# Rescheduling the S5 jobs, the conv diagonals and the decay matrices inside the mixer of a hybrid decoder layer

### What does this kernel compute?

```python
x += 0.5 * swiglu(rmsnorm(x))
u, z, xbc, dt = split(rmsnorm(x) @ w_in)
# S5: 32 groups x 16 channels, a 64-dim complex diagonal state each
y5 = s5_scan(u)                       # y = Re(C s) + D u, s_t = abar s_(t-1) + bbar u_t
v  = gelu(y5)
o5 = v * sigmoid(v @ w_glu + b_glu)
# SSD: 24 heads x 64, 4 groups of B/C, state 128, chunks of 128
xs, bm, cm = split(silu(conv_b + sum(conv_w[k] * xbc[:, k:k+l] for k in range(4))))
decay  = exp(where(mask, acum[i] - acum[j], -inf))
y_diag = (cm bm^T * decay) @ (xs * dt)
h      = h * exp(acum[last]) + bm^T @ (dstate * xs * dt)
y      = y_diag + exp(acum) * (cm @ h) ;  ys = (y + D xs) * silu(z)
o_ssd  = rmsnorm_per_group(ys)
x += concat(o5, o_ssd) @ w_out
x += 0.5 * swiglu(rmsnorm(x)) ; out = rmsnorm(x)
```

### What does the change do?

1. The phase table E gets two buffers (T3 is gone, its product is written into E itself), and U, Bq and E of job i are loaded as soon as job i - 2 has been evacuated.
2. The gelu writes into V, which lies on Yb, instead of U; some gelus stand at another place of the unit (gelu_at). The evacuation of the next "sy" waits for the store of v. s5_in is one unit earlier.
3. The conv diagonals of groups 1 to 3 are made by GpSimd ahead of the SSD part (diag_scr_pool), stored to DRAM and loaded back at s = 13.
4. v is loaded back into four freed buffers at K = 61 instead of 64, and the GLU jobs stand at K = 64 to 67 instead of 66 to 69; two of the four loads of om come after the GLU.
5. The differences and exponentials of a unit are made one unit sooner, and the L/R table of a tile is loaded sooner.
6. The order of stores and loads ahead of the SSD part is new: kt_scr, Tz and the S5 state come later, and the first "raw" evacuation waits for the stores of the diagonals, not of the kernel table.

```diff
@@ -236,7 +237,8 @@
     Bblk = Q.rearrange("p i c l h -> p i c (l h)")
     Cblk = cv.get([128, 16, 2, 128], BF16)
     assert cv.off == 80896
-    kbuf = [Carver(o_).get([128, 4, 128], BF16) for o_ in (51200, 52224, 108480, 25600, 26624, 27648, 103808, 104832)]
+    kbuf = [Carver(o_).get([128, 4, 128], BF16) for o_ in (80896, 31712, 108480, 25600, 26624, 27648, 103808, 104832)]
+    stg = [Carver(51200 + 1024 * k).get([128, 4, 128], BF16) for k in range(3)]
     cv = Carver(69632, 81920)
     Ec4, Es4 = [cv.get([128, 4, 256], F32) for _ in range(2)]
     ef = [cv.get([128, 4, 64], F32) for _ in range(4)]
...
     cv = Carver(84928, 94144)
-    T1, T2, T3 = [cv.get([128, 2, 256], F32) for _ in range(3)]
-    E = cv.get([128, 2, 256], F32)
+    T1, T2 = [cv.get([128, 2, 256], F32) for _ in range(2)]
+    E = [cv.get([128, 2, 256], F32) for _ in range(2)]
     fin = [cv.get([128, 16, 16], F32)]
     cv = Carver(97216, 106432)
     Yb = cv.get([128, 2, 272], F32)
+    V = Carver(97216).get([128, 2, 272], BF16)
     U = [cv.get([128, 2, NB], BF16) for _ in range(2)]
     st0 = cv.get([128, 2, 16, 16], F32)
     hist = cv.get([128, 2, 272], BF16)
...
-    vch = hflat[:, 4 * NT:4 * NT + 8192].rearrange("p (k j b) -> p k j b", k=4, j=8)
-    vsm = hflat[:, 4 * NT + 8192:8 * NT].rearrange("p (k j b) -> p k j b", k=4, j=4)
+    vch = [Carver(o_).get([128, 8, 256], BF16) for o_ in (84928, 89024, 97216, 101312)]
+    vsm = Carver(93120, 94144).get([128, 4, 4, 16], BF16)
 
     cv = Carver(0, 32768)
     wout = cv.get([128, 16, 1024], BF16)
...
         if s == 0:
-            return [K]
-        return [[K, K + 1], [K + 1, K + 2], [], []][(s - 1) % 4]
+            return [K + 1]
+        return [[K + 1, K + 2], [K + 2], [], []][(s - 1) % 4]
+
+    def diff_last(K):
+        s = K % 17
+        return K + 1 if s and s % 4 == 0 and K + 1 < NK_ else None
 
     def s5_in(i):
-        return 3 + 7 * i // 2
+        return 2 + 7 * i // 2
 
     def s5_out(i):
-        return s5_in(i) + (3 if i % 2 else 4)
+        return s5_in(i) + 4
+
+    def gelu_at(i):
+        K = s5_out(i) + 1
+        s = K % 17
+        if s and (s - 1) % 4 == 1:
+            return K + 1, 0
+        return K, 1 if s and (s - 1) % 4 == 3 else 0
 
     jobs = []
...
-            add_jobs((K_, 3), *[("glu", 0, n_ // 4, n_ % 4) for n_ in range(n0_, n1_)])
+        if 64 <= K_ < 68:
+            add_jobs((K_, 3), *[("glu", 0, n_ // 4, n_ % 4) for n_ in range(5 * (K_ - 64), 5 * (K_ - 63))])
         if K_ < NK_ and s_:
             add_jobs((K_, 3), ("smp", g_, 0, 16 * g_ + s_ - 1))
...
+        sp.dma_start(out=b_scr, in_=Bblk).then_inc(sem("bst"), 16)
         for scr, t, last in ((asc, PA, "PA2"), (vsc, PV, "PV2")):
+            if last == "PV2":
+                u_out_sp()
             sp.wait_ge(sem("d_act"), D_ACT[last])
             for k in range(5):
...
-    def diag_pool(g, ccs):
+    def diag_pool(ccs):
         for cc in ccs:
             for k in range(4):
-                pool.tensor_scalar(out=diag[:, cc, k, :], in0=ident, scalar1=cwb[:, g, cc, k:k + 1], scalar2=None, op0=ALU.mult).then_inc(sem("diag"), 1)
+                pool.tensor_scalar(out=diag[:, cc, k, :], in0=ident, scalar1=cwb[:, 0, cc, k:k + 1], scalar2=None, op0=ALU.mult).then_inc(sem("diag"), 1)
+
+    def diag_scr_pool():
+        pool.wait_ge(sem("c_id"), 32)
+        for n in range(15):
+            g, cc = 1 + n // 5, n % 5
+            for k in range(4):
+                i = pool.tensor_scalar(out=stg[n % 3][:, k, :], in0=ident, scalar1=cwb[:, g, cc, k:k + 1], scalar2=None, op0=ALU.mult)
+            i.then_inc(sem("dgw"), 1)
+            pool.wait_ge(sem("dgw"), n + 1)
+            if n:
+                pool.wait_ge(sem("dgst"), 16 * n)
+            pool.dma_start(out=dg_scr[g - 1, :, cc], in_=stg[n % 3].rearrange("p a b -> p (a b)")).then_inc(sem("dgst"), 16)
 
...
@@ -802,22 +831,21 @@
 
     def load_u_sp(i):
         if i >= 2:
-            sp.wait_ge(sem("v_out"), 32 * (i - 1))
-            wait_full(sp, "sy", 0, 1, i - 2)
+            wait_evac(sp, "sy", 0, 1, i - 2)
         for q in range(2):
             g = 2 * i + q
             sp.dma_start(out=U[i % 2][:, q, :], in_=u_scr[16 * g:16 * g + 16].rearrange("c j b -> j c b")).then_inc(sem("ul%d" % (i % 2)), 16)
         sp.dma_start(out=Bq[i % 2], in_=b_scr[:, i]).then_inc(sem("bl%d" % (i % 2)), 16)
 
     def load_e_sp(i):
-        if i:
-            sp.wait_ge(sem("rem"), i)
-        sp.dma_start(out=E, in_=e_scr[:, i]).then_inc(sem("el"), 16)
+        if i >= 2:
+            sp.wait_ge(sem("hist"), i - 1)
+        sp.dma_start(out=E[i % 2], in_=e_scr[:, i]).then_inc(sem("el%d" % (i % 2)), 16)
 
     def store_v_sp(i):
         sp.wait_ge(sem("gelu"), i + 1)
         for q in range(2):
-            sp.dma_start(out=v_scr[:, 2 * i + q], in_=U[i % 2][:, q, 0:272]).then_inc(sem("v_out"), 16)
+            sp.dma_start(out=v_scr[:, 2 * i + q], in_=V[:, q]).then_inc(sem("v_out"), 16)
 
     def store_om_sp(g, tt):
...
@@ -825,41 +853,60 @@
 
     def s5_slot_sp(K):
         for i in range(16):
-            if K == s5_out(i) + 2:
+            if K == gelu_at(i)[0] + 1:
                 store_v_sp(i)
-        for i in range(1, 16):
-            if K == s5_in(i) - 1 and i >= 2:
+        for i in range(2, 16):
+            if K == s5_out(i - 2) + 1:
                 load_u_sp(i)
-            if K == s5_in(i):
+            if K == s5_out(i - 2):
                 load_e_sp(i)
-        if K == 61:
+        if K == 3:
+            sp.wait_ge(sem("pz"), 2)
+            sp.wait_ge(sem("kst"), 128)
+            for j in range(8):
+                sp.dma_start(out=Tz[16 * j:16 * j + 16, :, 16 * j:128], in_=kt_scr[:, :, 0:128 - 16 * j]).then_inc(sem("tz"), 16)
+        if K == 60:
             sp.wait_ge(sem("fin"), 16)
             sp.wait_ge(sem("hist"), 16)
             sp.dma_start(out=s5p_d, in_=plast).then_inc(sem("st_s5"), 16)
             for c in range(2):
                 sp.dma_start(out=s5s_d[:, c], in_=fin[c]).then_inc(sem("st_s5"), 16)
-        if K == 62:
+        if K == 61:
             sp.wait_ge(sem("st_s5"), 48)
             sp.wait_ge(sem("v_out"), 512)
+            wait_evac(sp, "sy", 0, 1, 15)
+            for kt in range(4):
+                sp.dma_start(out=vch[kt], in_=v_scr[:, 8 * kt:8 * kt + 8, :, 0:256].rearrange("j g c b -> (g c) j b")).then_inc(sem("v_in"), 16)
+            for kt in range(4):
+                sp.dma_start(out=vsm[:, kt], in_=v_scr[0:4, 8 * kt:8 * kt + 8, :, 256:272].rearrange("j g c b -> (g c) j b")).then_inc(sem("v_in"), 16)
             sp.wait_ge(sem("omst"), 192)
-            for t in range(4):
+            for t in range(2):
                 sp.dma_start(out=om[t][:, 0:9, :], in_=om_scr[:, t]).then_inc(sem("omin%d" % t), 16)
-        if K == 64:
-            wait_full(sp, "z", 3, 4, 2)
-            for kt in range(4):
-                sp.dma_start(out=vch[:, kt], in_=v_scr[:, 8 * kt:8 * kt + 8, :, 0:256].rearrange("j g c b -> (g c) j b")).then_inc(sem("v_in"), 16)
-                sp.dma_start(out=vsm[:, kt], in_=v_scr[0:4, 8 * kt:8 * kt + 8, :, 256:272].rearrange("j g c b -> (g c) j b")).then_inc(sem("v_in"), 16)
 
     def ssd_first_sp():
         sp.wait_ge(sem("dst"), 240)
         load_rl_sp(0)
+        for b in range(8):
+            sp.wait_ge(sem("ktab"), b + 1)
+            g0 = 8 * (b // 2) + b % 2
+            sp.dma_start(out=kt_scr[:, g0:g0 + 7:2, :], in_=kbuf[b][0:16]).then_inc(sem("kst"), 16)
         sp.wait_ge(sem("xspill"), 144)
+        load_er_sp(0)
+        load_hs_sp(0)
+        load_rl_sp(1)
+        load_hs_sp(1)
+        sp.wait_ge(sem("u_out"), 64)
...
+        sp.wait_ge(sem("bst"), 16)
+        sp.wait_ge(sem("es"), 128)
+        load_u_sp(0)
+        load_e_sp(0)
+        load_u_sp(1)
+        load_e_sp(1)
         for q in range(2):
...
-                if s == 0 and g:
-                    load_rl_sp(tau + 1)
+                if s == 15 and g < 3:
+                    load_rl_sp(tau + 2)
             if K and (K - 1) % 17:
                 store_hs_sp(16 * ((K - 1) // 17) + (K - 1) % 17 - 1)
             if K < NK_ and s:
...
+            if s == 13 and g < 3:
+                wait_full(sp, "conv", g, 4, 4)
+                sp.dma_start(out=diag.rearrange("p a b c -> p a (b c)"), in_=dg_scr[g]).then_inc(sem("dgl"), 16)
             if s == 2 and g < 3:
                 sp.wait_ge(sem("cx"), g + 1)
                 sp.dma_start(out=conv0s, in_=conv0_d[:, g + 1]).then_inc(sem("c_conv0"), 16)
...
@@ -941,10 +991,14 @@
                 if g < 3 and s == 12:
                     pool.wait_ge(sem("c_conv0"), 16 * (g + 2))
                     pool.tensor_copy(out=raw_s[:, :, :, 0:3], in_=conv0s.rearrange("p c (b k) -> p c b k", b=16)).then_inc(sem("cx"), 1)
-                if g < 3 and s in (13, 14):
-                    if s == 13:
-                        wait_full(pool, "conv", g, 4, 4)
-                    diag_pool(g + 1, range(0, 3) if s == 13 else range(3, 5))
```

(145 more changed lines are left out.)

### What did one profiled run look like?

The page is one execution under the profiler, slowest core; times in us unless marked ns, Lnnn a source line. Parts: engine busy times, 40 slices in busy tenths (PEclk is TensorE's granted clock), DMA queues, the critical chain, the costliest instruction groups (busy, mean ns, idle before and its releaser), DMA issues.

```text
span 1978.4 us, 32086 instructions; the slowest of 8 cores (1962.9 to 1978.4 us)
## 1 busy us (share of the span) xinstructions
PE 1722.5 (87%) x10193; PEld 860.3 (43%) x10193; DVE 957.0 (48%) x1788; ACT 667.2 (34%) x1125; POOL 564.1 (29%) x792
## 2 busy tenths in 40 slices
PE   5999999999974977788688788848999999999997
PEld 1454564644541333333233333313445555645545
DVE  3653333345520768676658657644235432323345
ACT  3421111134332465465455455523112111111234
POOL 1685010076031445445535644321001000100000
PEclk9999999999987989799889888968999999999999
DMA  8803460022525633633533344576205050400012
GB/s 191 169 22 73 67 94 3 1 41 74 117 53 128 121 88 71 138 87 85 122 78 85 92 98 92 112 179 205 43 1 97 7 91 1 83 14 1 20 59 99
DMA packets 127372, 158.24 MB, mean 80 GB/s; under 512 B 21756, under 2 KB 98396, under 8 KB 125020
## 3 DMA queue, kind: packets, MB, share of 16 engines
q1 hardware_dynamic: 103948, 102.53, 19.7%
q0 software_dynamic: 23264, 53.67, 15.8%
HBM read 158.77 MB, written 46.86 MB: 104 GB/s over the span
## 4 chain that ended last, share of the span: by engine, by line
PE 71%; DVE 7%; issue 6%; DMA 5%; ACT 5%; SPq 3%; POOL 2%; DVEq 0%; ACTq 0%; POOLq 0%
PE ps L400 16%; PE ps L434 15%; PE ps L427 15%; PE ps L1031 9%; PE ps L1534 6%; PE ps L1044 3%; DMA arena<-b_scr 2%; DMA x<-xT 2%; PE ps L329 2%; PE ps L1764 2%; DVE h L337 1%; DVE ps L1375 1%; PE ps L1101 1%; POOL arena L772 1%; PE ps L1142 1%
## 5 line engine op out<-in xcount | busy, mean ns | idle before, releaser
L427 PE MATMUL ps<-h,arena 128*128 128x464 bf16 (+1 forms) x1760 | 354.0, 343 | 10.3 <-DVE h L337 7.6
L490 DVE TENSOR_TENSOR arena<-ps,arena 128x464 bf16<-128x464 f32 (+1 forms) x220 | 131.3, 597 | 461.4 <-PE ps L434 384.1
L434 PE MATMUL ps<-h,arena 128*128 128x464 bf16 (+1 forms) x1760 | 351.6, 343 | 0.0
L458 ACT ACTIVATE arena<-ps 128x464 f32<-128x464 f32 (+1 forms) x220 | 114.6, 522 | 641.5 <-PE ps L427 627.1
L400 PE MATMUL ps<-arena 128*128 128x464 bf16 (+1 forms) x1760 | 322.9, 342 | 3.1 <-DVE arena L490 2.0
L1031 PE MATMUL ps<-h,arena 128*128 128x512 bf16 (+1 forms) x1280 | 286.6, 377 | 42.0 <-ACT arena L1204 24.9
L474 DVE SCALAR_TENSOR_TENSOR x<-ps,x 128x464 f32<-128x464 f32 (+1 forms) x320 | 190.7, 598 | 118.5 <-PE ps L400 111.5
L427 PEld LDWEIGHTS ps<-h,arena 128*128 128x128 bf16 x1760 | 172.1, 98 | 158.0 <-issue 17.6
L400 PEld LDWEIGHTS ps<-arena 128*128 128x128 bf16 x1760 | 171.5, 98 | 147.6 <-issue 7.2
L434 PEld LDWEIGHTS ps<-h,arena 128*128 128x128 bf16 x1760 | 172.4, 98 | 142.4 <-issue 1.6
L1031 PEld LDWEIGHTS ps<-h,arena 128*128 128x128 bf16 x1280 | 114.4, 107 | 179.5 <-issue 97.7
(11 more groups left out here) (260 smaller groups left out, 2009.6 us busy)
## 6 DMA issues: line engine op xcount, KB each, us to landing
x<-esc SPq DMA_DIRECT2D x32, 384.0 KB, 6.0
x<-ssd SPq DMA_DIRECT2D x64, 192.0 KB, 3.2
ssds<-x SPq DMA_DIRECT2D x64, 192.0 KB, 2.1
arena<-ffn_wg POOLq DMA_DIRECT2D x22, 512.0 KB, 12.4
arena<-ffn_wu POOLq DMA_DIRECT2D x22, 512.0 KB, 14.2
arena<-ffn_wd POOLq DMA_DIRECT2D x22, 512.0 KB, 23.2
arena<-w_ssd POOLq DMA_DIRECT2D x8, 1024.0 KB, 14.5
x<-x_scr SPq DMA_DIRECT2D x8, 1024.0 KB, 16.0
```

What stands on the lines that cost most here:

```text
L427: mm = pe.matmul(pg[:, :w], wg_s(b, fc)[:, kc * 128:(kc + 1) * 128], h[:, kc, t0:t0 + w], start=(kc == 0), stop=(kc == 7))
L434: mm = pe.matmul(pu[:, :w], wu_s(b, fc)[:, kc * 128:(kc + 1) * 128], h[:, kc, t0:t0 + w], start=(kc == 0), stop=(kc == 7))
L458: act.activation(out=sg[n % 2][:, :w], in_=ps[n % 2][:, :w], func=AF.Silu).then_inc(sem("sgd"), 1)
L490: dve.tensor_tensor(out=actb[T % 2][:, fc, :w], in0=ps[2 + n % 2][:, :w], in1=sg[n % 2][:, :w], op=ALU.mult).then_inc(sem("prod"), 1)
```

### How long did it take before?

| | before |
|---|---|
| median of 3 runs, us | 1976.94 (1975.47 to 2122.77) |
| profiled execution, us | 1979.46 (span of its slowest core 1978.4) |
| TensorE matmul busy, whole span | 1722.5 us, 87% |
| TensorE busy, 530 to 620 us | 52.38 of 90 us, clock 0.79 |
| TensorE busy, 620 to 1356 us | 564.03 of 736 us, clock 0.85 |
| VectorE / ScalarE / GpSimd busy, 620 to 1356 us | 482.08 / 378.91 / 335.48 us |
| VectorE waits for E in the SSD part | 23.9 us in 3 waits |
| ScalarE table loads there | 67, of 1283 ns |
| chain that ended last | TensorE 71%, VectorE 7%, issue 6%, DMA 5%, ScalarE 5% |

### Did it help?

Faster: a run takes 1.1% less time than it did.

The changed kernel takes 1954.49 us (median of 4 runs, 1950.34 to 2023.56) against 1976.2 us before: ratio 0.9886, 95% interval 0.9862 to 0.9911. That is 21.7 us, where 63 were forecast. The execution of 2023.56 us is of a slower state, with a granted clock of 0.90 to 0.91 on four cores; the ratios leave such executions out, and the other three have a median of 1953.14 us.

What follows compares the result with a forecast made beforehand. TensorE was taken to bound the kernel, with the holes in it to win: 15 + 22 + 6 + 8 + 6 + 6 = 63 us, so 1977 - 63 = 1914 us, 1886 to 1948 us in 8 of 10 cases.

Steps and rivals of the forecast that it cites:

- the wait for the kernel-table stores: Start of the SSD part: TensorE's 24.9 us stand at the first raw tile goes; 22 us counted as won.
- the late memset: Start of the SSD part: GpSimd's diagonals delay the memset freeing the first evacuation of u; 7 us lost.
- the 55 estimated: GpSimd ahead of the SSD part: 60 diagonals with 15 issues and waits take 55 us.
- the 42 forecast: GpSimd ahead of the SSD part: 60 diagonals at 0.7 us each take 42 us.
- an idle time of 48.3 us: GpSimd's idle time, into which the forecast put an estimated 55 us of diagonals, issues and waits.
- B and U loads: Units: waits of 24.5 us nearly vanish, since gelu and its store no longer hold U; 22 us won.
- the second phase table: Units: VectorE's 23.9 us for the single table showed on TensorE only as short bank waits; 6 us won.
- the decay matrices: Units: of 25.8 us waiting for decay exponentials, 11.7 us near the end stay; one unit of lead wins 8 us.
- fewer switches to the gelu: Units: bank waits behind the normalisation, 26.3 us, come from table loads and order; fewer switches win 6 us.
- the GLU's wait for v: End of the units: this 12.7 us wait goes; net 6 us won.
- the burst of loads: Before the GLU: it stays, and sigmoid switches fall among the last units, leaving net 6 us of 12.7 us.
- The forecast's way to a slower kernel: GpSimd's serial stores take over 100 us, push the u stage 50 us; earlier loads win only some 40 us: 1987 us.

Runs made afterwards that it cites:

- three edits: Changed kernel with seven diagonal stores after the u-stage memsets, weight loads of groups 1 and 2 three units later, two om reloads at K = 65: 1904.55 us.
- the third edit: Changed kernel with the first two reloads of om issued at K = 65 instead of right behind v at K = 61: 1935.03 us.

### Why was the prediction wrong: three new waits were not priced, and the decay waits grew?

The forecast was 1914 us (1886 to 1948), measured 1954.49 us. The direction was right, the size a third of it.

**The main cause.** The change opened three waits of TensorE that the forecast did not have, or had too small: behind a memset made late on GpSimd at the start of the SSD part, behind a store of v in the units, and behind a state load at the end of them. With three edits that take them away together, the kernel took 1904.55 us, 49.9 us less than the changed kernel. That is more than the 40.5 us by which the forecast missed. Not all of it was lost by the change, as the third edit (om reloaded later) is also better than what the kernel had before, and some waits that the forecast did not count went away. By stage, slowest core against slowest core of the profiled executions (core 4 before, core 5 after), and by the medians of all cores, in us won:

| | forecast | slowest core | medians |
|---|---|---|---|
| up to the first sample-state matmul | 15 | 6.5 | 6.9 |
| from the first to the 59th ("units 1 to 59") | 42 | 28.3 | 29.4 |
| from the 59th to the output projection ("last stretch") | 6 | -12.0 | -5.6 |

**The start of the SSD part: gain right, price wrong.** The forecast counted 22 us from the wait for the kernel-table stores (24.9 us) and 7 us for the late memset, net 15. The wait went. With the last seven of the fifteen diagonal stores made behind the memset the units started at 622.9 us instead of 647.5 us before (medians over cores): the gain is 24.6 us. But the price was not 7 us: making and storing all the diagonals took 64.3 us (480.0 to 544.4 us), not the 55 estimated. The 60 diagonals themselves took 37.8 us, less than the 42 forecast, and the fifteen issues 9.0 us; the rest, 17.5 us, is waiting. Each of the fifteen steps waits on GpSimd itself and for the store of the step before, and two of those waits were over 4 us. TensorE stood 17.14 us, and undoing this order alone gave 19.4 us. The failed step is the price: a chain of fifteen serial round trips was estimated too short, and it ran against an idle time of 48.3 us that had no room for it. The 2 us above 17.1 would fit TensorE's slower start after the wait: behind the wait eight 512-column matmuls took 3.57 us, and eight of the same took 1.89 us in the kernel before.

**The units: one collision missed, one term with the wrong sign, and luck in the rest.** Forecast were 22 us for B and U loads, 6 for the second phase table, 8 for the decay matrices, 6 for fewer switches to the gelu, 42 us in all. The stretch of units 1 to 59 went from 618.0 to 588.6 us, 29.4 us; with the weight loads of two groups moved three units later to 582.5 us, 35.5 us. The waits of TensorE between these marks, medians of the 8 cores: those for B and U fell from 21.8 us to nothing, as forecast. Those for the decay exponentials (the next decay differences need the banks that ScalarE's exponential frees), 8 us of which were to go, grew instead, from 8.8 to 23.7 us. No gain of the earlier differences shows, and this term was 23 us too high, more than the collision cost. Two things hid it. The waits of the convolution for a bank behind ScalarE's normalisation fell from 26.4 to 14.4 us, where 6 us were forecast; on core 5 ScalarE made 56 table loads between 600 and 1345 us instead of 67. And the waits of the sample unit's convolution, 8.6 us for GpSimd's diagonals and 4.2 us for ScalarE, went away, for which the forecast had no term. That the 35.5 us come near 42 is therefore partly luck. Why the decay waits grew was not tested.

Not seen at all: with v written onto Yb, the next S5 output may be evacuated only when the store of v has landed. In the profiled execution one of those stores was issued 0.1 us behind a weight load of 2 MB and let VectorE go 17 us later; TensorE stood 14.0 us, on all cores 11.4 us or more. Moving those loads alone gave 10.5 us, and left at most 1.2 us of such a wait.

**The end of the units: the wrong row was priced.** The forecast took the GLU's wait for v (12.7 us) as won, and 6 us net. It said that the burst of loads stays; it did not say what then waits for the burst. v came early, but a 192 KB state load now stood in the same queue behind 2.1 MB of v, 2.3 MB of om and a table of 384 KB, with 2.5 MB of weights on GpSimd's queue beside it; the load was issued at 1244.61 us and ScalarE went on at 1274.95 us. TensorE waited 28.4 us for the exponentials instead of for v. On core 5 the last stretch went from 83.3 to 93.8 us. With om reloaded four units later it was 73.1 us at the median and the kernel took 1935.03 us, 19.5 us less. om is not what held the load to the end: it had landed by about 1253 us, and the table directly ahead of the state load only when the weight loads were done, 30.3 us after its issue. With om moved away, the next such table, issued among the weight loads, still took 29.3 us. The traces so point to the weight loads as the other half of this wait; no run moved them. With the whole end put back the kernel took 1944.43 us, against 1958.62 us for the changed kernel on the same chip: as made, this part of the change cost 13 to 14 us.

**The slowest core decides.** In the changed kernel the last stretch took 75.2 us on one core and 94.3 us on another (81.5 to 87.6 us before). The fastest core went from 1962.9 to 1913.5 us, 49.4 us, the slowest from 1978.4 to 1954.8 us, 23.6 us, and the metric is the slowest. The forecast was worked out from the rows of one core, and the range had no term for loads that land later on some cores. The spread is not random: in each of the pairs of cores 0 and 1, 2 and 3, 4 and 5, 6 and 7, the one that came to the 59th unit later took longer for the last stretch (75.3 and 91.5 us, 78.2 and 94.3, 86.7 and 93.8, 75.2 and 90.8). The same held for all four pairs when the changed kernel was run again, and in every run with one or all of the three edits. What the two cores of a pair share was not tested.

**The other side.** The forecast's way to a slower kernel was a u stage pushed by 50 us, by stores that take over 100 us. The mechanism was the right one to fear, a chain of stores one by one, with 64.3 us and a wait of 17 us instead.

### What carries over to other kernels?

When a load is moved earlier, look at what is queued behind it at its new place, and how soon that is needed: a wait taken from one consumer can come back at another that is closer to the critical path. Look at the other queues too, for what they load at that time. A buffer laid over one whose reader is a DMA turns the landing time of that DMA into a wait of an engine, so it should be priced at its worst landing beside the large transfers nearby, not at the median. Work put into an engine's idle time must be costed with its round trips, and whatever the next stage waits for should stand ahead of it.

### What did the runs show of the hardware?

A store of 136 KB (two of 68 KB), issued on SyncE's queue while 2 MB were loaded on GpSimd's, let its waiter go 17.5 us later. With the 2 MB load moved away TensorE waited at most 1.2 us for such a store. The state loads of 192 KB take 3.9 us at the median in the same profile. The Trainium skill, "DMA: Bandwidth & Descriptors", section "Queues, rings and completion order", says that each DMA engine takes turns between the queues it has work for; the trace agrees in that a small transfer on its own queue was still slowed by a large one on another. The same section says that within a queue's ring the descriptors are consumed in order; the trace agrees in that the state load issued behind the 384 KB table in SyncE's queue landed with it, 30.2 us after its issue where the table took 30.3 us. That table takes 7.0 us at the median of the whole profile.

Behind the burst the issue itself took long: one store issue of SyncE lasted 17.54 us at 1254.25 us, where most last 0.34 us. And the same program's burst took different times on the cores. Three windows on core 5, each line with the busy time (and number of instructions) of TensorE, of its weight loads, of VectorE, ScalarE and GpSimd, then granted clock, DMA share and GB/s:

```profile
1230.00:1250.00 20.00, 18.96 (x134) 8.29 (x132) 17.19 (x38) 11.70 (x21) 11.34 (x13) 1.00 0.84 220
1250.00:1275.00 25.00, 0.00 (x0) 0.00 (x0) 0.24 (x2) 0.05 (x1) 0.00 (x0) 0.56 0.97 180
1275.00:1285.00 10.00, 7.26 (x33) 2.57 (x33) 2.92 (x7) 6.38 (x8) 4.76 (x4) 0.57 0.22 66
```

While TensorE stood, the DMA engines were busy 0.97 of the time and moved 180 GB/s. TensorE's clock was 1.00 before it stood still, 0.56 while it stood, and 0.57 in the 10 us after, close to the 1.2 GHz of its two levels: a pair of matmuls of the decay differences took 0.80 us there and 0.48 us ahead of the wait. A long wait costs more than its own length.

Left open: how much of the gain in the units each part made by itself (the second phase table, the gelus' places, the decay matrices) was not run, only read from the waits. Open too are why the waits for the decay exponentials grew, what moving the weight loads away from the end of the units would give, and why the later core of each pair takes longer there.
